# Retention's products with the streams' states on 32-wide tiles of the array, and a new order of its units

## The chip, the cores and the metric

The kernel runs on one core of a Trainium2 chip. The metric is the device time of one execution in microseconds (us). The engines named below are TensorE (PE, with PEld for its weight loads), VectorE (DVE), ScalarE (ACT), GpSimd (POOL) and SyncE (SP, which issues the weight DMAs).

## The reference

One inference step over two layers: 512 tokens of a new prompt and 8 running streams of 16 tokens, 640 tokens together, of width 1024. The change lies in the token mixer of layer 0, multi-scale retention with 8 heads (key width 128, value width 256):

```python
def retention_scan(q, k, v, s0):
    ...
    def step(s, inp):
        qi, ki, vi = inp
        scores = jnp.einsum('bnhd,bmhd->bhnm', qi, ki) * decay_in[None]
        o = (jnp.einsum('bhnm,bmhe->bnhe', scores, vi)
             + jnp.einsum('bnhd,bhde->bnhe', qi, s) * decay_q[None, :, :, None])
        s = (decay_c[None, :, None, None] * s
             + jnp.einsum('bmhd,bmhe->bhde', ki * decay_k[None, :, :, None], vi))
        return s, o
...
    o = (o - mu) * lax.rsqrt(var + GN_EPS)
    y = (jax.nn.silu(g) * o.reshape(B, L, RET_V)).astype(xn.dtype) @ w_out
```

For the prompt the state s starts at zero; each of the 8 streams has its own state s0, 128 x 256 for a head. The rest of the network (four SwiGLU feed-forward phases, stick-breaking attention, two input embeddings, norms) is untouched.

## The kernel before

All 640 tokens are processed together, in 5 token blocks of 128: four of the prompt, and block 4, which holds the 8 streams of 16 tokens side by side. Every product with a weight matrix is done in three passes of rounded parts (`mm3`, L362), in units of two PSUM banks; there are four such units, used in turn. A *use* is one filling of a unit: TensorE fills it and counts `s_fill`, VectorE reads it out and counts `s_free`. Before TensorE fills a unit it waits until the use four places earlier is free, and as `s_free` is one count, that means all uses up to that one, in the order of the list.

The list of uses of the retention phase is written out by hand in `RET_BODY` (two heads; hh is 0 or 1 in the names) and run for four steps, the last step by `RET_LAST`. Each of the five engines has its own program, which must follow this order. For a head h:

- `V`, `U`: values of the head for all tokens (L483); VectorE writes them to vn.
- `Tk`: the keys are transposed (kn). `SC`: scores of each token block with itself (sc).
- `g0`, `g1`: two projections (L362) that make the output gate sg. After each, VectorE scales (`gate`, L1398) and makes the low part of a later weight (`split`, L1200).
- `KV`: products of keys and values of the prompt's blocks, which VectorE sums to prefix states sp_ (L1408, L1411).
- `OS`: outputs of the streams' block (L543, L545): 8 matmuls, one for a stream, in which qm holds the queries of stream s in its 16 columns and zeros in the other 112; then the block's own scores.
- `OP`: outputs of the prompt's blocks (L549, L552). VectorE then takes the group norm of all outputs (bn_stats, bn_aggr, seven small steps) and writes o_n (L1442).
- `SS0`, `SS1`: what the streams' states gain (L558), four streams in each, with km the keys of stream s in its 16 rows and zeros in the other rows. VectorE adds it to s0 (`states`, L1368), ScalarE scales s0, and POOL stores it and loads the next head's.
- `q1`, `k1` (or `Q0`, `K0`): projections of the next head's queries and keys. VectorE rotates each (`turn`: four instructions, L1325 to L1331, in the middle of which ScalarE swaps the two halves, and a `split`).
- `TO0`, `TO1`: o_n is transposed (L565); VectorE multiplies it with the gate and splits it (`to`, L1357, L1359).

After two heads come `w0` to `w7`, the output projection, added to x (L1461).

All matmuls of `OS` and `SS` are fp32, which run as two instructions each (two passes).

Of the kernel before, what the change touches and what calls it, by code (L numbers as in the profile page):

```python
# [26 lines left out]
P = 128  # L27
D = 1024
KT = D // P
SEQ, STREAMS, STEP = 512, 8, 16  # L30
# [32 lines left out]
for _h in range(2):  # L63
    RET_BODY += ["q1", "TO00", "TO01", "k1"] if _h else []
    RET_BODY += [f"V{_h}", f"U{_h}", f"Tk{_h}", f"SC{_h}", f"g{_h}0", f"g{_h}1",
                 f"KV{_h}", f"OS{_h}", f"OP{_h}", f"SS{_h}0", f"SS{_h}1"]

RET_LAST = [u for u in RET_BODY if u not in ("g11", "SS10", "SS11")]
RET_LAST += ["g11", "TO10", "TO11", "SS10", "SS11"] + [f"w{d}" for d in range(KT)]
RET_BODY += ["Q0", "TO10", "TO11", "K0"] + [f"w{d}" for d in range(KT)]  # L70
# [74 lines left out]
def trunk(nc, phases, xT, pT, gains, wst, ones_d, ident_d, negtri_d, cs_d, dec_d, rmask_d, smask_d, gpow_d,  # L145
# [6 lines left out]
    with ctx:  # L152
# [29 lines left out]
        with ExitStack() as s:  # L182
# [3 lines left out]
            smask = sb("smask", [P, STREAMS], F, s)  # L186
# [4 lines left out]
            km = sb("km", [P, STREAMS, P], F, s)  # L191
            qm = sb("qm", [P, STREAMS * (P + STEP)], F, s)
# [161 lines left out]
        def _(pe):  # L354
# [96 lines left out]
            def ret(c):  # L451
# [37 lines left out]
                def body(i, uses, first=False):  # L489
                    for idx, use in enumerate(uses):  # L490
# [48 lines left out]
                        elif use[:2] == "OS":  # L539
                            pe.wait_ge(s_qm, CREDIT + h + 1)  # L540
                            pe.wait_ge(s_s0, 16 * (1) + 16 * h)
                            for s in range(STREAMS):
                                nc.tensor.matmul(f[:, 0:DV], qm[:, s * P:(s + 1) * P], s0[:, s, :],  # L543
                                                 start=s == 0, stop=False)
                            last = nc.tensor.matmul(f[:, 0:DV], sc[:, 4, :], vn[:, 4, :], start=False, stop=True)  # L545
# [8 lines left out]
                        elif use[:2] == "SS":  # L554
                            pe.wait_ge(s_km, CREDIT + h + 1)
                            half = int(use[3])
                            for s in range(4):
                                last = nc.tensor.matmul(f[:, s * DV:(s + 1) * DV], km[:, 4 * half + s, :], vn[:, 4, :],  # L558
                                                        start=True, stop=True)
# [154 lines left out]
        def _(act):  # L714
# [133 lines left out]
            def ret(c):  # L848
# [9 lines left out]
                def body(i, uses):  # L858
# [31 lines left out]
                    for hh in range(2):  # L890
                        h = 2 * i + hh
                        if hh:
                            swap(free("q1"))
                            split("q1")
                            to(0)
                            swap(free("k1"))
                            split("k1")
# [4 lines left out]
                        if not late:  # L902
                            gate(f"g{hh}1", 1)
# [5 lines left out]
                                             scale=gpow[:, h, 0:1]).then_inc(s_stp, 1)  # L909
                        act.wait_ge(s_gn, CREDIT + 7 * h + 2)  # L910
                        nc.scalar.activation(gn[:, 1, :], gn[:, 0, :], ACT.Sqrt).then_inc(s_groot, 1)
                        if late:
                            gate("g11", 1)
                        else:
                            states(hh)
                    if not last:
                        swap(free("Q0"))
                        split("Q0")
                    to(1)
                    if last:  # L920
                        states(1)
                    if not last:
                        swap(free("K0"))
                        split("K0")
# [125 lines left out]
        def _(pool):  # L1050
# [19 lines left out]
            def ret(c):  # L1070
# [21 lines left out]
                def body(i, last):  # L1092
                    for hh in range(2):
# [3 lines left out]
                        nc.gpsimd.tensor_copy(qm[:].rearrange("p (s c) -> p s c", s=STREAMS)[:, :, 0:STEP],  # L1097
                                              qf[:, SEQ:TOK].rearrange("p (s c) -> p s c", s=STREAMS)).then_inc(s_qm, 1)

                        pool.wait_ge(s_free, CREDIT + o + RET_BODY.index(f"Tk{hh}") + n_u * i + 1)  # L1100
                        nc.gpsimd.tensor_tensor(km[:], kn[:, 4, :].unsqueeze(1).to_broadcast([P, STREAMS, P]),
                                                smask[:].unsqueeze(2).to_broadcast([P, STREAMS, P]),
# [83 lines left out]
        def _(dve):  # L1186
# [128 lines left out]
            def ret(c):  # L1315
# [17 lines left out]
                def body(i, uses):  # L1333
# [36 lines left out]
                    for hh in range(2):  # L1370
                        h = 2 * i + hh
                        gk = 7 * h
                        if hh:
                            turn("q1", h)
                            to(0)
                            turn("k1", h)
# [25 lines left out]
                        if not late:  # L1402
                            gate(1)
# [401 lines left out]
```

## Time and profile before

| | |
|---|---|
| median of 3 runs | 3065.66 us (3062.18 to 3069.85) |
| profiled execution, its time | 3061.49 us |
| profiled execution, its span | 3059.6 us |
| PE busy | 2983.9 us, 98% of the span |
| DVE busy | 1358.9 us, 44% |
| ACT busy | 879.2 us, 29% |
| POOL busy | 221.9 us, 7% |
| mean granted clock of TensorE | 0.99 of full speed |

The profiled execution's time is 1.9 us more than its span, the part before the first and after the last instruction. The share of busy time is an average over the eight phases; the retention phase, about 490 to 1077 us after the start, is the one that the change touches.

### The profile page before, as it was taken

To read this page: it belongs to the slowest core of one execution; us is meant where nothing else is said; L and a number is where in the kernel's file an instruction comes from. 1 tells how busy PE (TensorE), PEld (TensorE's weight loads), DVE (VectorE), ACT (ScalarE), POOL (GpSimd) and SP (SyncE) were. 2 spreads that over 40 slices of the span, in tenths; PEclk is the share of its full clock that TensorE was granted. 3 is DMA by queue.
4 is the path that set the end of the run, shared out by engine and by line. 5 is a ranking of instruction groups with operands and counts; after the bars stand their busy time and mean duration, and the time that the engine had idled before them with its cause. 6 is when DMAs were issued, how large, how long until landed. Compare 5 with 4: busy or idle time off the path is not lost.

```text
span 3059.6 us, 48650 instructions
## 1 busy us (share of the span) xinstructions
PE 2983.9 (98%) x20094; PEld 2936.6 (96%) x20094; DVE 1358.9 (44%) x1669; ACT 879.2 (29%) x978; POOL 221.9 (7%) x191
## 2 busy tenths in 40 slices
PE   8999999999999999999999999999999989999997
PEld 7999999999999999999998999999999979999997
DVE  5334344545454643333445334345455463333344
ACT  4212123322232432221333212124434442121242
POOL 2000003111110100000011000002000010000011
PEclk9999999999999999999999999999999999999998
DMA  3222223232232222222221222223222112222221
GB/s 126 76 76 69 76 69 120 88 105 96 93 114 73 99 85 72 73 76 76 69 83 63 76 76 69 77 68 122 76 79 78 67 50 76 76 76 76 71 74 55
DMA packets 68029, 245.90 MB, mean 80 GB/s; under 512 B 7952, under 2 KB 8224, under 8 KB 66880
## 3 DMA queue, kind: packets, MB, share of 16 engines
q1 hardware_dynamic: 58608, 204.67, 20.2%
q0 software_dynamic: 9296, 39.40, 3.5%
q8 instruction: 98, 1.61, 0.2%
q14 instruction: 27, 0.22, 0.0%
HBM read 226.74 MB, written 17.30 MB: 80 GB/s over the span
## 4 chain that ended last, share of the span: by engine, by line
PE 93%; DVE 4%; ACT 1%; issue 1%; DMA 0%; POOL 0%; POOLq 0%; SPq 0%; DVEq 0%; ACTq 0%
PE ps L362 74%; PE ps L607 7%; PE ps L483 4%; PE ps L652 1%; PE ps L543 1%; PE ps L579 1%; DVE x_lo L1205 1%; PE ps L676 1%; PE ps L642 0%; PE ps L549 0%; PE ps L537 0%; PE ps L668 0%; ACT e L970 0%; PE ps L552 0%; DVE w_lo L1200 0%
## 5 line engine op out<-in xcount | busy, mean ns | idle before, releaser
L362 PE MATMUL ps<-x_hi,w_hi 128*128 128x320 f32 x3584 | 825.3, 312 | 27.3 <-DVE x_lo L1205 20.4
L362 PE MATMUL ps<-x_lo,w_hi 128*128 128x320 f32 x3584 | 819.5, 310 | 0.0
L362 PE MATMUL ps<-x_hi,w_lo 128*128 128x320 f32 x3584 | 819.2, 310 | 0.0
L727 ACT ACTIVATE w_hi<-raw 128x1024 fp32r<-128x1024 f32 (+1 forms) x386 | 402.6, 1043 | 1270.7 <-PE ps L362 1100.7
L362 PEld LDWEIGHTS ps<-x_hi,w_hi 128*128 128x128 f32 x3584 | 599.8, 188 | 34.8 <-DVE x_lo L1205 15.0
L362 PEld LDWEIGHTS ps<-x_lo,w_hi 128*128 128x128 f32 x3584 | 601.2, 188 | 0.0
L362 PEld LDWEIGHTS ps<-x_hi,w_lo 128*128 128x128 f32 x3584 | 601.0, 188 | 0.0
L1200 DVE TENSOR_TENSOR w_lo<-raw,w_hi 128x1024 fp32r<-128x1024 f32 (+1 forms) x386 | 474.1, 1228 | 97.7 <-ACT w_hi L727 86.7
L362 PE MATMUL ps<-g_hi,w_lo 128*128 128x320 f32 x1408 | 320.3, 308 | 0.0
L362 PE MATMUL ps<-g_lo,w_hi 128*128 128x320 f32 x1408 | 320.2, 308 | 0.0
L362 PE MATMUL ps<-g_hi,w_hi 128*128 128x320 f32 x1408 | 320.1, 308 | 0.0
L1276 DVE SCALAR_TENSOR_TENSOR x<-ps,x 128x640 f32 (+1 forms) x96 | 79.2, 825 | 370.1 <-PE ps L362 370.1
L362 PEld LDWEIGHTS ps<-g_hi,w_lo 128*128 128x128 f32 x1408 | 234.8, 188 | 0.0
L362 PEld LDWEIGHTS ps<-g_hi,w_hi 128*128 128x128 f32 x1408 | 234.7, 188 | 0.0
L362 PEld LDWEIGHTS ps<-g_lo,w_hi 128*128 128x128 f32 x1408 | 234.7, 188 | 0.0
L1254 DVE TENSOR_TENSOR scr<-ps,scr 128x640 f32<-128x640 f32 x88 | 72.5, 824 | 331.9 <-PE ps L362 331.5
L791 ACT ACTIVATE g_hi<-scr 128x640 f32 (+1 forms) x88 | 65.0, 739 | 533.1 <-DVE scr L1254 533.1
L1247 DVE TENSOR_TENSOR scr<-ps,rstd 128x640 f32<-128x640 f32 x88 | 72.5, 824 | 271.2 <-PE ps L362 271.1
L1060 POOL COPY ssum<-sq 128x640 f32<-128x640 f32 x9 | 9.1, 1007 | 1866.5 <-ACT sq L738 1863.7
L1063 POOL TENSOR_TENSOR ssum<-ssum,sq 128x640 f32<-128x640 f32 x63 | 113.4, 1800 | 161.7 <-ACT sq L738 160.3
L607 PE MATMUL ps<-x_hi,w_hi 128*128 128x320 f32 x384 | 120.8, 315 | 0.9 <-DVE x L1276 0.9
L607 PE MATMUL ps<-x_lo,w_hi 128*128 128x320 f32 x384 | 119.9, 312 | 0.0
(195 smaller groups left out, 3191.6 us busy)
## 6 DMA issues: line engine op xcount, KB each, us to landing
raw<-wst SPq DMA_DIRECT2D x356, 512.0 KB, 3.4
raw<-wst SPq DMA_DIRECT2D x32, 384.0 KB, 3.0
s<-st_d POOLq DMA_DIRECT2D x8, 1024.0 KB, 5.2
sts_o<-s POOLq DMA_DIRECT2D x16, 512.0 KB, 3.2
rd<-dec_d POOLq DMA_DIRECT2D x8, 640.0 KB, 4.2
kc<-kc_d POOLq DMA_DIRECT2D x8, 512.0 KB, 3.9
vc<-vc_d POOLq DMA_DIRECT2D x8, 512.0 KB, 4.7
x<-xT SPq DMA_DIRECT2D x8, 320.0 KB, 6.8
```

The source lines that it names most:

```text
L362: last = nc.tensor.matmul(out[:, h, :], a, b[:, HALF * h:HALF * (h + 1)], start=start and q == 0, stop=stop and q == 2, skip_group_check=True)
L483: last = nc.tensor.matmul(out, a, b[:, p, w], start=part == 0 and k == 0 and q == 0 and t % 2 == 0, stop=part == 1 and k == 3 and q == 2, ...
L543: nc.tensor.matmul(f[:, 0:DV], qm[:, s * P:(s + 1) * P], s0[:, s, :], start=s == 0, stop=False)
L579: return nc.tensor.matmul(z[:, z0:z0 + w], bk[rows, par, b * P:(b + 1) * P], bq[rows, par, b * P:end], start=start, stop=False, skip_group ...
L607: last = nc.tensor.matmul(ps[:, bank, 0:HALF], a, b[:, xb, cols], start=n == 0 and q == 0, stop=n == len(blocks) - 1 and q == 2)
L727: nc.scalar.activation(w_hi[:, (c["n"] + m) % 2, 0:cols], raw[:, r, 0:cols], ACT.Copy).then_inc(s_whi, 1)
L791: nc.scalar.activation(g_hi[:, 2 * i + j // 2, :], scr[:, j // 2, :], ACT.Copy).then_inc(s_ghi, 1)
L1063: nc.gpsimd.tensor_tensor(ssum[:], ssum[:], sq[:, d % 2, :], ALU.add).then_inc(s_ssum, 1)
L1200: tt(w_lo[:, p, 0:cols], raw[:, r, 0:cols], w_hi[:, p, 0:cols].bitcast(F), ALU.subtract).then_inc(s_wlo, 1)
L1247: tt(halves(t), acc(u), halves(rstd[:]), ALU.mult).then_inc(s_free, 1)
L1254: tt(halves(t), acc(u), halves(scr[:, 2 + j // 2, :]), ALU.mult).then_inc(s_free, 1)
L1276: stt(out=xd, in0=acc(u), scalar=0.5, in1=xd, op0=ALU.mult, op1=ALU.add).then_inc(s_free, 1)
```

## The change

Three things change, all in the retention phase.

1. `OS`: qm is now two columns of queries for each pair of streams. The matmul of a stream has a weight of 32 columns (its own 16, and 16 of zeros in the place of the other stream of its pair), and writes 32 rows of the unit, at row 32 * pair. There are still 8 matmuls with 256 columns each, in the order first stream of all four pairs, then second.
2. `SS`: km is now two copies of the keys (rows of even streams, rows of odd streams). The matmul of a stream takes only the 32 rows of its pair of streams. Still 8 matmuls with 256 columns each, four in each half.
3. The order of uses in a head: `KV` goes ahead of `g1`, and `q` goes ahead of `SS0` and `SS1`. VectorE's and ScalarE's programs follow: the prefix sums come ahead of `gate(1)`, and `turn(q)` ahead of `states`. In the last head only `KV` and `g1` would be concerned, and there `g1` stood behind the outputs already, so that its order stays.

```diff
 RET_BODY = []
-for _h in range(2):
-    RET_BODY += ["q1", "TO00", "TO01", "k1"] if _h else []
-    RET_BODY += [f"V{_h}", f"U{_h}", f"Tk{_h}", f"SC{_h}", f"g{_h}0", f"g{_h}1",
-                 f"KV{_h}", f"OS{_h}", f"OP{_h}", f"SS{_h}0", f"SS{_h}1"]
-
-RET_LAST = [u for u in RET_BODY if u not in ("g11", "SS10", "SS11")]
+for _h, (_q, _k) in enumerate((("q1", "k1"), ("Q0", "K0"))):
+    RET_BODY += [f"V{_h}", f"U{_h}", f"Tk{_h}", f"SC{_h}", f"g{_h}0", f"KV{_h}", f"g{_h}1", f"OS{_h}", f"OP{_h}",
+                 _q, f"SS{_h}0", f"SS{_h}1", f"TO{_h}0", f"TO{_h}1", _k]
+RET_LAST = [u for u in RET_BODY if u not in ("g11", "Q0", "SS10", "SS11", "TO10", "TO11", "K0")]
 RET_LAST += ["g11", "TO10", "TO11", "SS10", "SS11"] + [f"w{d}" for d in range(KT)]
-RET_BODY += ["Q0", "TO10", "TO11", "K0"] + [f"w{d}" for d in range(KT)]
+RET_BODY += [f"w{d}" for d in range(KT)]
 RET_STEPS = H_RET // 2
...
             rmask = sb("rmask", [P, TT, P], F, s)
-            smask = sb("smask", [P, STREAMS], F, s)
+            smask = sb("smask", [P, 2], F, s)
             gpow = sb("gpow", [P, H_RET, 2], F, s)
...
             kn = sb("kn", [P, TT, P], F, s)
-            km = sb("km", [P, STREAMS, P], F, s)
-            qm = sb("qm", [P, STREAMS * (P + STEP)], F, s)
+            km = sb("km", [P, 2, P], F, s)
+            qm = sb("qm", [P, STREAMS // 2, 2, 2 * STEP], F, s)
             rstd_t = sb("rstd_t", [P, TT], F, s)
...
                             pe.wait_ge(s_s0, 16 * (1) + 16 * h)
-                            for s in range(STREAMS):
-                                nc.tensor.matmul(f[:, 0:DV], qm[:, s * P:(s + 1) * P], s0[:, s, :],
-                                                 start=s == 0, stop=False)
-                            last = nc.tensor.matmul(f[:, 0:DV], sc[:, 4, :], vn[:, 4, :], start=False, stop=True)
+                            for odd in range(2):
+                                for pair in range(STREAMS // 2):
+                                    nc.tensor.matmul(f[32 * pair:32 * (pair + 1), 0:DV], qm[:, pair, odd, :],
+                                                     s0[:, 2 * pair + odd, :], start=odd == 0, stop=False,
+                                                     skip_group_check=True)
+                            last = nc.tensor.matmul(f[:, 0:DV], sc[:, 4, :], vn[:, 4, :], start=False, stop=True,
+                                                    skip_group_check=True)
                         elif use[:2] == "OP":
...
                             half = int(use[3])
-                            for s in range(4):
-                                last = nc.tensor.matmul(f[:, s * DV:(s + 1) * DV], km[:, 4 * half + s, :], vn[:, 4, :],
-                                                        start=True, stop=True)
+                            for odd in range(2):
+                                for pair in range(2):
+                                    rows, s = slice(64 * half + 32 * pair, 64 * half + 32 * (pair + 1)), 2 * pair + odd
+                                    last = nc.tensor.matmul(f[:, s * DV:(s + 1) * DV], km[rows, odd, :], vn[rows, 4, :],
+                                                            start=True, stop=True, skip_group_check=True)
                         elif use[:2] == "TO":
...
-                    for hh in range(2):
+                    for hh, (q, k) in enumerate((("q1", "k1"), ("Q0", "K0"))):
                         h = 2 * i + hh
-                        if hh:
-                            swap(free("q1"))
-                            split("q1")
-                            to(0)
-                            swap(free("k1"))
-                            split("k1")
                         split(f"V{hh}")
...
                         gate(f"g{hh}0", 0)
-                        if not late:
-                            gate(f"g{hh}1", 1)
...
                                              scale=gpow[:, h, 0:1]).then_inc(s_stp, 1)
+                        if not late:
+                            gate(f"g{hh}1", 1)
                         act.wait_ge(s_gn, CREDIT + 7 * h + 2)
...
                             gate("g11", 1)
+                            to(1)
+                            states(1)
                         else:
+                            swap(free(q))
+                            split(q)
                             states(hh)
-                    if not last:
-                        swap(free("Q0"))
-                        split("Q0")
-                    to(1)
-                    if last:
-                        states(1)
-                    if not last:
-                        swap(free("K0"))
-                        split("K0")
+                            to(hh)
+                            swap(free(k))
+                            split(k)
                     for d in range(KT):
...
                         apart(pool)
-                        nc.gpsimd.tensor_copy(qm[:].rearrange("p (s c) -> p s c", s=STREAMS)[:, :, 0:STEP],
-                                              qf[:, SEQ:TOK].rearrange("p (s c) -> p s c", s=STREAMS)).then_inc(s_qm, 1)
+                        by_pair = qf[:, SEQ:TOK].rearrange("p (b c) -> p b c", c=2 * STEP)
+                        nc.gpsimd.tensor_copy(qm[:, :, 0, 0:STEP], by_pair[:, :, 0:STEP])
+                        nc.gpsimd.tensor_copy(qm[:, :, 1, STEP:2 * STEP],
+                                              by_pair[:, :, STEP:2 * STEP]).then_inc(s_qm, 1)
                         pool.wait_ge(s_free, CREDIT + o + RET_BODY.index(f"Tk{hh}") + n_u * i + 1)
-                        nc.gpsimd.tensor_tensor(km[:], kn[:, 4, :].unsqueeze(1).to_broadcast([P, STREAMS, P]),
-                                                smask[:].unsqueeze(2).to_broadcast([P, STREAMS, P]),
+                        nc.gpsimd.tensor_tensor(km[:], kn[:, 4, :].unsqueeze(1).to_broadcast([P, 2, P]),
+                                                smask[:].unsqueeze(2).to_broadcast([P, 2, P]),
                                                 ALU.mult).then_inc(s_km, 1)
...
                         gk = 7 * h
-                        if hh:
-                            turn("q1", h)
-                            to(0)
-                            turn("k1", h)
-
                         use = f"V{hh}"
...
                         gate(0)
-                        if not late:
-                            gate(1)
...
                                ALU.add).then_inc(s_kvs if t < 3 else s_free, 1)
+                        if not late:
+                            gate(1)
...
                             gate(1)
+                            to(1)
+                            states(1)
                         else:
+                            turn(("q1", "Q0")[hh], h + 1)
                             states(hh)
-                    if not last:
-                        turn("Q0", 2 * i + 2)
-                    to(1)
-                    if last:
-                        states(1)
-                    if not last:
-                        turn("K0", 2 * i + 2)
+                            to(hh)
+                            turn(("k1", "K0")[hh], h + 1)
                     for d in range(KT):
...
     seen = np.stack([strict, strict & same], 1)
-    smask = a[:, None] // STEP == np.arange(STREAMS)[None, :]
+    smask = a[:, None] // STEP % 2 == np.arange(2)[None, :]
     negtri = np.stack([-(a[:, None] >= a[None, :]).astype(f32), -np.ones((P, P), f32)], 1)
```

TensorE's program at the end of a head, from the streams' outputs to the next head's keys (qm, km: masked queries and keys; s: the streams' states; o_n: normed outputs). Before:

```order
L543 MATMUL ps<-s,qm 128x256 [waits s_s0,s_qm,s_free]
L543 MATMUL ps<-s,qm 128x256 x7
L545 MATMUL ps<-vn,sc 128x256
...
L558 MATMUL ps<-vn,km 128x256 [waits s_km,s_free]
L558 MATMUL ps<-vn,km 128x256 x3
...
L362 MATMUL ps<-x_hi,w_hi 128x320 [waits s_wlo,s_free]
...
L565 MATMUL ps<-ident,o_n 128x128 [waits s_free]
L565 MATMUL ps<-ident,o_n 128x128 x4
...
L362 MATMUL ps<-x_hi,w_hi 128x320 [waits s_wlo,s_free]
```

The first row of L362 here is the queries' projection, the second the keys'. The same place after the change:

```order
L545 MATMUL ps<-s,qm 32x256 [waits s_s0,s_qm,s_free]
L545 MATMUL ps<-s,qm 32x256 x7
L548 MATMUL ps<-vn,sc 128x256
...
L362 MATMUL ps<-x_hi,w_hi 128x320 [waits s_wlo,s_free]
...
L565 MATMUL ps<-vn,km 128x256 [waits s_km,s_free]
L565 MATMUL ps<-vn,km 128x256 x3
...
L572 MATMUL ps<-ident,o_n 128x128 [waits s_free]
L572 MATMUL ps<-ident,o_n 128x128 x4
...
L362 MATMUL ps<-x_hi,w_hi 128x320 [waits s_wlo,s_free]
```

The queries' projection moved ahead of the states' update, so that the use four places ahead of the keys' projection, for which its s_free waits, is now the first half of the update.

VectorE's program behind the normed outputs, before:

```order
L1442 TENSOR_SCALAR o_n<-ps,mv,gn 128x256 x4
L1368 TENSOR_TENSOR s<-s,ps 128x1024 [waits s_fill] x2
L1325 TENSOR_TENSOR scr<-ps,rd 128x640 [waits s_rd,s_fill]
L1327 TENSOR_TENSOR qf<-scr,cs 128x640 [waits s_free]
L1329 TENSOR_TENSOR scr<-scr,cs 128x640 [waits s_swap]
L1331 TENSOR_TENSOR qf<-qf,scr 128x640 [waits s_rt]
L1200 TENSOR_TENSOR w_lo<-raw,w_hi 128x1024 [waits s_whi]
L1357 TENSOR_TENSOR scr<-ps,sg 128x640 [waits s_ylo,s_gate,s_fill]
```

And after the change:

```order
L1438 TENSOR_SCALAR o_n<-ps,mv,gn 128x256 x4
L1326 TENSOR_TENSOR scr<-ps,rd 128x640 [waits s_rd,s_fill]
L1328 TENSOR_TENSOR qf<-scr,cs 128x640 [waits s_free]
L1330 TENSOR_TENSOR scr<-scr,cs 128x640 [waits s_swap]
L1332 TENSOR_TENSOR qf<-qf,scr 128x640 [waits s_rt]
L1201 TENSOR_TENSOR w_lo<-raw,w_hi 128x1024 [waits s_whi]
L1369 TENSOR_TENSOR s<-s,ps 128x1024 [waits s_fill] x2
L1358 TENSOR_TENSOR scr<-ps,sg 128x640 [waits s_ylo,s_gate,s_fill]
```

The states' update moved behind the queries' rotation and the split of a weight.

## Rows read from the trace of the kernel before

**Rows 1.** The page: engines' busy time, and the chain that ended last.

```profile
PE 2983.9 (98%) x20094; PEld 2936.6 (96%) x20094; DVE 1358.9 (44%) x1669; ACT 879.2 (29%) x978; POOL 221.9 (7%) x191
...
PE 93%; DVE 4%; ACT 1%; issue 1%; DMA 0%; POOL 0%; POOLq 0%; SPq 0%; DVEq 0%; ACTq 0%
```

**Rows 2.** Waits of PE, 480 to 1060 us: total us, times, longest.

```profile
PE ps L362 <- DVE o_n L1442: 5.2, 7, 0.8
```

**Rows 3.** Timeline of PE, third head: start us, us, instruction, [idle before <- releaser].

```profile
683.44 3.62 PE L543 MATMUL ps<-s,qm 128*128 128x256 f32 x16
686.90 0.59 PE L545 MATMUL ps<-vn,sc 128*128 128x256 f32 x2
...
690.35 3.62 PE L558 MATMUL ps<-vn,km 128*128 128x256 f32 x16
694.75 0.56 PE L362 MATMUL ps<-x_hi,w_hi 128*128 128x320 f32 x2 [0.78 <-DVE o_n L1442]
...
701.89 1.25 PE L565 MATMUL ps<-ident,o_n 128*128 128x128 f32 x10
702.90 0.54 PE L362 MATMUL ps<-x_hi,w_hi 128*128 128x320 f32 x2
```

**Rows 4.** Timeline of DVE, third head.

```profile
684.60 1.34 DVE L1411 TENSOR_TENSOR sp_<-ps,sp_ 128x256 f32<-128x256 f32 x3
...
696.35 2.34 DVE L1368 TENSOR_TENSOR s<-s,ps 128x1024 f32<-128x1024 f32 x2
702.21 0.83 DVE L1325 TENSOR_TENSOR scr<-ps,rd 128x640 f32<-128x640 f32 x1 [3.52 <-PE ps L362]
...
707.34 0.82 DVE L1357 TENSOR_TENSOR scr<-ps,sg 128x640 f32<-128x640 f32 x1
...
712.07 0.82 DVE L1325 TENSOR_TENSOR scr<-ps,rd 128x640 f32<-128x640 f32 x1
```

**Rows 5.** Groups of PE by form: count | busy us, mean ns | idle before.

```profile
L543 PE MATMUL ps<-s,qm 128*128 128x256 f32 x128 | 28.9, 379 | 0.0
```

**Rows 6.** Timeline of PE, logits on two 64-row tiles, attention phase.

```profile
2115.25 2.74 PE L579 MATMUL ps<-bq,bk 64*128 64x256 f32 x20
2117.92 0.86 PE L642 MATMUL ps<-bqs,kc 128*128 128x32 f32 x6
```

**Rows 7.** Groups by form of the same logits, 2115.2 to 2117.7 us.

```profile
L579 PE MATMUL ps<-bq,bk 64*128 64x256 f32 x4 | 1.4, 425 | 0.0
L579 PE MATMUL ps<-bq,bk 64*128 64x128 f32 x8 | 1.3, 284 | 0.0
L579 PE MATMUL ps<-bq,bk 64*128 64x512 f32 x4 | 1.2, 590 | 0.0
L579 PE MATMUL ps<-bq,bk 64*128 64x384 f32 x4 | 1.0, 483 | 0.0
```

**Rows 8.** Windows: length, engines' busy us (instructions), granted clock, DMA share, GB/s.

```profile
499.90:503.40 3.50, 1.28 (x10) 1.19 (x10) 1.99 (x4) 0.00 (x0) 1.50 (x2) 1.00 0.42 150
503.40:506.80 3.40, 3.33 (x15) 3.33 (x16) 2.92 (x5) 2.36 (x3) 1.54 (x2) 0.50 0.00 0
...
1616.10:1619.50 3.40, 1.14 (x6) 0.89 (x6) 3.37 (x4) 0.65 (x2) 1.99 (x2) 1.00 0.00 0
1619.50:1629.80 10.30, 7.00 (x23) 6.20 (x24) 9.15 (x9) 4.60 (x6) 4.15 (x2) 0.50 0.17 51
...
2488.00:2494.00 6.00, 3.04 (x20) 2.77 (x20) 4.38 (x8) 2.66 (x4) 2.21 (x2) 1.00 0.26 89
```

**Rows 9.** Windows of L483 alone: the values of heads 0 and 1 (PE, PEld).

```profile
503.47:519.41 15.94, 15.94 (x120) 15.89 (x120) 0.90 0.21 67
563.39:577.87 14.48, 14.48 (x120) 14.40 (x120) 1.00 0.23 78
```

**Rows 10.** Timeline of PE and DVE, end of the last head.

```profile
1047.87 0.53 PE L362 MATMUL ps<-y_hi,w_hi 128*128 128x320 f32 x2 [0.33 <-issue]
...
1046.94 0.83 DVE L1359 TENSOR_TENSOR y_lo<-scr,y_hi 128x640 fp32r<-128x640 f32 x1 [0.80 <-ACT y_hi L874]
```

## The prediction

> **What bounds the kernel now.** I read the page first: PE is busy 98% of the span, DVE 44%, and the chain that ended last lies on PE for 93% [rows 1]. So an instruction taken off PE is worth its time, but only where PE then finds its next unit free. The change touches the retention phase alone, so I read next PE's waits there: the one that repeats is 5.2 us in 7 waits of a projection (L362) for o_n (L1442), one for each head but the last [rows 2]. Then I laid PE's and DVE's timelines of the third head side by side; the heads repeat within a tenth of a us. To be seen there: OS takes 683.44 to 686.90, 3.46 us; OP ends, and SS begins, at 690.35; SS also issues for 3.46 us, and the queries' projection q starts at 694.75, after 0.78 us for o_n; q ends at 701.89, the two transposes TO take 1.01 us, and the keys' projection k starts at 702.90 [rows 3]. DVE meanwhile starts to rotate the queries at 702.21 and is through with that and with a weight's split at 707.34 [rows 4]; nobody on PE waits for it.
>
> **OS on 32 columns.** 16 passes (two for each of 8 matmuls) of 256 columns take 3.46 us now, 0.216 us each [rows 3], in all 8 heads (128 passes, 28.9 us) [rows 5]. The new form has the same 16 passes, on four column tiles. If the four run side by side, each has four passes of its own: 4 x 0.216 = 0.87 us. If they don't, it stays at 3.46. No row here has a tile of 32 columns. The nearest is the logits of the attention phase, on two tiles of 64 rows: 20 passes with 4 x 256 + 8 x 128 + 4 x 512 + 4 x 384 = 5632 columns [rows 7], which at 0.216 us for 256 columns would take 4.75 us one after the other; they take 2.67 us from their first start to the next group's [rows 6], so 1.78 times as fast, near the 2 that two tiles can give, entry and exit included. So independent tiles do overlap here, in fp32 as well, and I take the lower end with 0.2 us for going into tiles and out: x = 1.1 us, bounds 0.87 and 3.66. The saving in the path is 3.46 - 1.1 = 2.36 us a head.
>
> The Trainium skill's page "TensorEngine Tiling (Array Packing)" gives up to 4 times for a dimension of 32 under Theoretical Speedup, which no run here shows; by it OS and SS both would shrink to an estimated 0.87 us. The same page, under PSUM Bottleneck, warns that tiles speed up TensorE but not the reading of PSUM; that speaks against this change, and the next part finds it so in the rows.
>
> **SS, and the order.** SS gets shorter too: two 32-row tiles in each half, so 3.46 us becomes at most 1.73 and perhaps 0.87, plus 0.2. But look what follows it. Four places ahead of k stands now SS0, so k may not start before DVE has added the first half of the states' update. DVE comes to that only after o_n, the rotation of q and the split: `states` now stands behind `turn(q)`. From the rows: q's end at 701.89 to the end of rotation and split at 707.34 is 5.45 us [rows 3, 4], which holds two exchanges with ScalarE that the order doesn't change; one half of `states` takes 1.21 us (2.34 for two that overlap a little) [rows 4]; I add 0.13 us until PE starts. So k starts 5.45 + 1.21 + 0.13 = 6.79 us after q's end, where it started 1.01 after it. PE has only SS and TO to do in that time, 1.1 to 1.9 and 1.0 us: it stands for 3.9 to 4.7 us in each of seven heads. SS's saving is thereby worth nothing.
>
> Sum from OP's end to k's start: before 702.90 - 690.35 = 12.55 us; after 7.14 (q) + 6.79 = 13.93, so 1.38 us more, although the wait for o_n is gone (q now covers it: o_n is ready 694.75 - 690.35 = 4.4 us behind OP's end, q takes 7.14). With OS: 1.38 - 2.36 = -0.98 us a head, 7 x -0.98 = -6.9 us. In the last head no q or k follows; OS gives -2.36, SS nothing: w0 starts at 1047.87, when the first y_lo is done (1046.94 + 0.83), and PE would only wait longer there [rows 10]. Together -9.2 us, or 8x - 18.0 for any x.
>
> **Edits at nothing.** KV ahead of g1 moves the prefix sums, which end at 685.94 [rows 4]; with OS shorter by 2.36 us OP would come to need them near 685.8, so in the old place they would just have bound; in the new they lie under g1. POOL's smaller km and two copies for qm lie under V and under the rotation; s0's stores and load start some 7 us later in a head, but have k and V, 7.1 and 14.5 us [rows 3, 9], and more until the next OS. No DMA is added. While k runs, DVE still has states' second half and `to`, 1.13 and 4.73 us (707.34 to 712.07 [rows 4]), and k takes 7.1: V and w0 find their units and y_lo ready.
>
> **The clock.** This is the cost that the change adds unasked. After a stretch with PE busy 1.28 of 3.50 us the granted clock fell to half (1.2 GHz) for the next 3.4 us; after 1.14 of 3.40 us busy it was half for 10.3 us; a stretch with 3.04 of 6.00 us busy passed at the full 2.4 GHz [rows 8]. The values of head 0, which hold the first of these, took 15.94 us against 14.48 in head 1: 1.46 us [rows 9]. The new wait for k is of the kind of the first two: about 2.5 of 6.8 us busy, the idle part in one piece. Bounds: nothing, or twice 1.46 where the half clock lasts longer. I take 1.46 for each of the seven and half of it at the last head's longer wait: 7 x 1.46 + 0.7 = 10.9 us.
>
> The Trainium skill ("TensorE: Matmul & The Clock Gate", Part 1) states that activity releases the throttle and idling brings it back; the rows agree, and it is the rule by which a change that only takes work off PE can lose.
>
> **Sum.** -9.2 + 10.9 = +1.7 us: no change that can be told. A measurement here tells about 0.3%, 9.2 us. The profiled execution, 3061.5 us, becomes 3063.2; it lay 4.2 us below the median of the three runs, by which it would be 3067.4. I put 3065.
>
> **The rivals.**
> *The clock holds.* For it: 3.04 of 6.00 us busy did not bring it down. Against: the other two rows, which are nearer to 2.5 of 6.8. Then -9.2 us, 3052 to 3056: at the edge of faster.
> *No wait at k, the tiles pay in full* (the "4 times" above). Against: the order of s_free is one count and the DVE rows leave no slack. Per head -2.36 - (4.40 - 1.07) = -5.7, seven times, and -2.4: -42 us, 3020 to 3024.
> *Column tiles don't overlap* (the slower side). Place: OS, at 3.66 us. Then 8 x 3.66 - 18.0 = +11.3, with the clock +22: 3073 to 3084. With the clock's 10.9 it decides from x = 2.0 on, that is where four tiles run hardly faster than two. For it: column tiles, unlike the row tiles in the rows, each need a moving stream over all 128 rows.
> *The clock's half rate lasts twice as long* at each wait, as in the 10.3 us row: +20.4 instead of 10.9, so +11 us, 3073 to 3077.
>
> **How the numbers follow.** Forecast 0.55 (its own range 3056 to 3074), clock holds 0.15, full gain 0.04, column tiles alone 0.13, long half clock 0.13. Faster: 0.04 and somewhat over half of the clock's 0.15 = 0.14. Slower: 0.13 + 0.13 = 0.26. Same: 0.60. The range leaves out the full gain and the upper half of the slower cases: 3053 to 3079.
>
> **What the profile would show.** Right: the 32-column matmuls issue in about 1.1 us a head; PE's list of waits has projections waiting for the states' update (`s`) seven times, 3.9 to 4.7 us each, and none for o_n; the granted clock of the keys' projection is below full in most heads, and that projection takes 8 to 9 us, not 7.1. Wrong: a wait at k under 3 us (a step of DVE's chain is faster than read), the 32-column matmuls over 2 us, or k at full clock.

## The result, and the profile after

The changed kernel takes 3074.92 us (median of 17 runs, 3069.38 to 3079.24), the kernel before beside it 3066.21 us (17 runs, 3060.38 to 3070.10): a ratio of 1.0029, with an interval of 1.0022 to 1.0037. So the change costs 6.7 to 11.3 us, about 8.7. The time lies in the predicted range, but the forecast was that no change could be told, and one is told: it is slower. The profiled execution took 3072.36 us, 10.9 more than that of before.

The page of the changed kernel, against [rows 1]: busy time and the chain that ended last.

```profile
PE 2967.6 (97%) x20094; PEld 2918.4 (95%) x20094; DVE 1367.5 (45%) x1669; ACT 878.4 (29%) x978; POOL 206.1 (7%) x199
...
PE 93%; DVE 3%; ACT 1%; issue 1%; POOL 0%; DMA 0%; POOLq 0%; DVEq 0%; ACTq 0%; SPq 0%
```

PE is busy for 16 us less than before, in a span that is 11 us longer. Where it waits, 480 to 1060 us, against [rows 2] (total us, times, longest):

```profile
PE ps L362 <- DVE s L1369: 29.5, 7, 4.3
...
PE ps L362 <- issue: 2.7, 1, 2.7
PE ps L553 <- DVE sp_ L1405: 0.5, 1, 0.5
```

The seven waits for o_n are gone, and seven waits of 4.2 us for the states' update stand in their place. PE's timeline of the third head, against [rows 3]; OS is now L545, SS L565, TO L572:

```profile
686.12 1.07 PE L545 MATMUL ps<-s,qm 128*32 128x256 f32 x16
687.12 0.70 PE L548 MATMUL ps<-vn,sc 128*128 128x256 f32 x2
...
697.81 1.16 PE L565 MATMUL ps<-vn,km 32*128 32x256 f32 x16
698.90 1.31 PE L572 MATMUL ps<-ident,o_n 128*128 128x128 f32 x10
704.51 0.85 PE L362 MATMUL ps<-x_hi,w_hi 128*128 128x320 f32 x2 [4.30 <-DVE s L1369]
...
713.18 0.28 PE L483 MATMUL ps<-w_hi,x_hi 128*128 128x256 f32 x1
```

From OS's start to the next group's it is 687.12 - 686.12 = 1.00 us, where it was 3.46. SS takes 1.09, where it was 3.46. The keys' projection then starts 6.70 us behind q's end (704.51 - 697.81), after 4.30 us of idling, and its first pair of matmuls alone lasts 0.85 us, not 0.54. DVE in the same stretch, against [rows 4]:

```profile
698.04 0.82 DVE L1326 TENSOR_TENSOR scr<-ps,rd 128x640 f32<-128x640 f32 x1 [1.28 <-PE ps L362]
...
702.03 1.22 DVE L1201 TENSOR_TENSOR w_lo<-raw,w_hi 128x1024 fp32r<-128x1024 f32 x1
703.17 2.35 DVE L1369 TENSOR_TENSOR s<-s,ps 128x1024 f32<-128x1024 f32 x2
```

The update stands behind rotation and split, and its first half ends just before 704.51. Windows of the changed kernel (columns as in [rows 8]): the third head's keys' projection in its two parts, the stretch about the start of the fourth head's (763.54), and the start of w0 in the last head.

```profile
704.50:708.00 3.50, 3.49 (x13) 3.50 (x14) 2.29 (x3) 2.82 (x3) 1.03 (x2) 0.51 0.52 195
708.00:713.18 5.18, 5.18 (x37) 5.18 (x36) 1.84 (x3) 0.74 (x1) 0.99 (x4) 1.00 0.52 186
762.50:769.40 6.90, 5.86 (x22) 5.87 (x23) 4.89 (x6) 3.56 (x4) 1.07 (x2) 0.51 0.61 228
1052.70:1056.10 3.40, 3.40 (x15) 3.40 (x14) 2.73 (x3) 1.29 (x2) 0.00 (x0) 0.51 0.02 5
```

In the third head the granted clock is half, 1.2 GHz, for 3.4 us from k's start, so k takes 8.67 us (713.18 - 704.51) instead of 7.12. In the fourth head it is half for 6.8 us, from 0.9 us before k's start, and k takes 9.78 us. From the first values matmul of head 0 to that of head 7, the stretch which holds the seven waits, the windows are, first before, then after:

```profile
503.47:1003.99 500.52, 491.73 (x3328) 477.43 (x3328) 258.88 (x396) 137.20 (x153) 69.34 (x65) 1.00 0.28 97
```

```profile
504.98:1009.67 504.69, 472.31 (x3327) 456.44 (x3328) 261.14 (x397) 137.03 (x154) 56.85 (x73) 0.96 0.28 95
1009.67:1051.93 42.26, 39.11 (x299) 36.76 (x298) 22.83 (x43) 13.52 (x15) 1.21 (x2) 1.00 0.25 84
1051.93:1083.43 31.50, 29.93 (x192) 29.70 (x193) 24.83 (x23) 17.09 (x22) 11.18 (x9) 0.95 0.25 91
```

PE does 19 us less in those 500 us and needs 4.17 us more; the mean granted clock went from 1.00 to 0.96.

### The profile page after: what moved, and what is told of

The parts are those of the page before. It is cut to its first block, busy times and chain, and to the rows that moved or that the text cites. A ratio compares the mean times of both kernels' runs of the same rounds, so it can differ in the third digit from the quotient of the medians.

```text
span 3070.7 us, 48658 instructions
## 1 busy us (share of the span) xinstructions
PE 2967.6 (97%) x20094; PEld 2918.4 (95%) x20094; DVE 1367.5 (45%) x1669; ACT 878.4 (29%) x978; POOL 206.1 (7%) x199
## 4 chain that ended last, share of the span: by engine, by line
PE 93%; DVE 3%; ACT 1%; issue 1%; POOL 0%; DMA 0%; POOLq 0%; DVEq 0%; ACTq 0%; SPq 0%
PE ps L362 76%; PE ps L614 7%; PE ps L483 4%; PE ps L659 1%; PE ps L586 1%; DVE x_lo L1206 1%; PE ps L683 1%; PE ps L649 1%; PE ps L553 0%; DVE w_lo L1201 0%; PE ps L675 0%; PE ps L537 0%; ACT e L969 0%; PE ps L556 0%; PE ps L383 0%
## 5 line engine op out<-in xcount | busy, mean ns | idle before, releaser
L362 PE MATMUL ps<-x_hi,w_hi 128*128 128x320 f32 x3584 | 831.4, 313 | 52.5 <-DVE s L1369 29.5
L362 PE MATMUL ps<-x_lo,w_hi 128*128 128x320 f32 x3584 | 823.7, 311 | 0.0
L362 PE MATMUL ps<-x_hi,w_lo 128*128 128x320 f32 x3584 | 822.5, 311 | 0.0
L362 PEld LDWEIGHTS ps<-x_hi,w_hi 128*128 128x128 f32 x3584 | 605.5, 190 | 59.3 <-issue 20.8
L362 PEld LDWEIGHTS ps<-x_lo,w_hi 128*128 128x128 f32 x3584 | 605.8, 190 | 0.0
L362 PEld LDWEIGHTS ps<-x_hi,w_lo 128*128 128x128 f32 x3584 | 605.6, 190 | 0.0
L362 PE MATMUL ps<-g_hi,w_hi 128*128 128x320 f32 x1408 | 320.0, 307 | 0.0
L362 PE MATMUL ps<-g_hi,w_lo 128*128 128x320 f32 x1408 | 320.0, 307 | 0.0
L362 PE MATMUL ps<-g_lo,w_hi 128*128 128x320 f32 x1408 | 319.8, 308 | 0.0
L362 PEld LDWEIGHTS ps<-g_hi,w_hi 128*128 128x128 f32 x1408 | 234.9, 187 | 0.0
L362 PEld LDWEIGHTS ps<-g_lo,w_hi 128*128 128x128 f32 x1408 | 234.8, 187 | 0.0
L362 PEld LDWEIGHTS ps<-g_hi,w_lo 128*128 128x128 f32 x1408 | 234.8, 187 | 0.0
```

Source lines behind the costliest of these rows:

```text
L362: last = nc.tensor.matmul(out[:, h, :], a, b[:, HALF * h:HALF * (h + 1)], start=start and q == 0, stop=stop and q == 2, skip_group_check=True)
```

## The experiments

Each kernel's stretches, read in the same way from its own trace, in us: *seven heads* from head 0's first values matmul to head 7's; *last head* from there to w0; *w0 on* to the next stage's first matmul; *attention* from the first to the last matmul of the attention phase's projections; *at 1.2 GHz* how much of the seven heads the granted clock was half.

| kernel | seven heads | last head | w0 on | attention | at 1.2 GHz |
|---|---|---|---|---|---|
| before | 500.52 | 43.88 | 29.36 | 406.29 | 3.3 |
| before, again | 500.88 | 43.90 | 29.35 | 411.00 | 3.4 |
| changed | 504.69 | 42.26 | 31.50 | 410.96 | 35.8 |
| changed, again | 506.69 | 42.26 | 31.50 | 412.86 | 41.0 |
| tiles alone | 498.91 | 42.34 | 32.11 | 406.79 | 27.3 |
| order alone | 514.00 | 43.82 | 29.36 | 406.59 | 17.1 |
| wait filled | 496.22 | 42.26 | 29.36 | 406.30 | 6.8 |
| early states | 465.79 | 42.44 | 30.71 | 406.22 | 6.1 |
| early states, again | 464.51 | 42.47 | 29.35 | 411.03 | 3.4 |
| early states, full width | 492.10 | 43.81 | 29.36 | 406.57 | 3.5 |
| early states, OS alone | 476.05 | 42.26 | 29.36 | 404.61 | 3.4 |
| early states, later split | 464.98 | 42.39 | 29.36 | 406.27 | 3.4 |

**Both kernels again**, unedited, one run each.

> The kernel before, unchanged, for a second profile. Theory (the waits and clock falls at the keys' projections, 3.4 us in seven heads, are only part of the 8.7 us; the rest is where TensorE's half-rate stretches happen to fall in the other phases, and the late start of the retention phase): in this profile the start of the retention phase and the attention phase differ from the first profile of before by 1 us or more each. Rival (the rest is the change's own, everywhere): every phase repeats the first profile of before within 0.5 us.

> The changed kernel, unchanged, for a second profile. Theory: the seven heads take again 3 to 5 us more than before, with the wait for the states' update at 4.1 to 4.3 us and a clock fall at each; the attention phase differs from the first profile of after by 1 us or more. Rival: the attention phase again takes 4 to 5 us more than in before's profiles.

Measured: 3067.35 and 3075.87 us, 8.5 apart. The seven heads grew by 5.81 us this time (500.88 to 506.69), a little more than the 3 to 5 expected. The start of the retention phase differed by 0.81 us between the two profiles of before (head 0 at 503.47 and 504.28), under the expected 1. The attention phase, whose code the change doesn't touch, took 4.7 us longer in the second profile of before than in the first, so a difference of one pair of profiles there can't be put down to the change.

**Tiles alone**: the kernel before with the new OS and SS and their operands, in the old order of units.

```diff
-                            for s in range(STREAMS):
-                                nc.tensor.matmul(f[:, 0:DV], qm[:, s * P:(s + 1) * P], s0[:, s, :],
...
+                                    nc.tensor.matmul(f[32 * pair:32 * (pair + 1), 0:DV], qm[:, pair, odd, :],
...
-                                last = nc.tensor.matmul(f[:, s * DV:(s + 1) * DV], km[:, 4 * half + s, :], vn[:, 4, :],
...
+                                    last = nc.tensor.matmul(f[:, s * DV:(s + 1) * DV], km[rows, odd, :], vn[rows, 4, :],
```

> The 32-wide tiles of OS and SS in the old order of units. Theory (tiles work, four at a time; what is lost is lost by the order and by the clock): OS takes 1.1 us instead of 3.46, the queries' projection still starts 4.4 us behind OP's end, as it waits for the normed outputs, so that the wait grows from 0.8 to about 3.2 us; -2.36 us a head, 8 heads, -19 us; the clock falls at some of these seven waits, +5 to +11 us. Sum 8 to 14 us faster than before. Rival (the tiles themselves cost something elsewhere, which the prediction missed): less than 4 us faster, or slower.

Measured: 3064.21 us, ratio 0.9996 (0.9987 to 1.0005): no change. The theory missed by its 8 us and more. The rival's time came true, but not by tiles that don't pay: its waits of PE are

```profile
PE ps L362 <- DVE o_n L1451: 21.8, 7, 3.2
...
PE ps L553 <- DVE sp_ L1420: 3.0, 8, 0.5
```

By the changed kernel's rows tiles take 2.46 us off OS and 2.37 off SS, 33.8 us in seven heads. Of these 1.6 arrived. The waits for o_n grew from 5.2 us [rows 2] to 21.8, and those for sp_, 2.6 us in the seven heads, are new: 19.2 together. The granted clock was half for 24 us more: in five of the seven heads the queries' projection behind the wait took 8.46 to 9.89 us instead of 7.14, 9.8 us together. With the 1.6 that makes 30.6, most of the 33.8.

**Order alone**: the changed kernel with the products at full width, as they were.

```diff
 RET_BODY += [f"V{_h}", f"U{_h}", f"Tk{_h}", f"SC{_h}", f"g{_h}0", f"KV{_h}", f"g{_h}1", f"OS{_h}", f"OP{_h}",
              _q, f"SS{_h}0", f"SS{_h}1", f"TO{_h}0", f"TO{_h}1", _k]
...
-                                    nc.tensor.matmul(f[32 * pair:32 * (pair + 1), 0:DV], qm[:, pair, odd, :],
...
+                                nc.tensor.matmul(f[:, 0:DV], qm[:, s * P:(s + 1) * P], s0[:, s, :],
```

> The new order of units with full-width OS and SS. Theory: the keys' projection starts 6.79 us behind the queries' end, 13.93 us behind OP's end instead of 12.55: +1.38 us in seven heads, +9.7 us; the wait for the states' update is 6.79 - 1.01 - 3.46 = 2.3 us, and the clock falls at some of them, 0 to +8 us. Sum 10 to 18 us slower than before. Rival (the order is harmless, the tiles cost): within 4 us of before, with no wait over 1 us at the keys' projection.

Measured: 3078.20 us, ratio 1.0051 (1.0037 to 1.0064), 15.6 us slower, as expected. Its row of the same wait:

```profile
PE ps L362 <- DVE s L1360: 14.0, 7, 2.1
```

The order by itself loses, though its waits are half as long, since SS at full width fills the other half with work. Seven heads take 13.5 us more. In four of them k is 1.5 us longer, at half clock (8.66 to 8.68 us), 6.2 us together; that leaves 7.3, or 1.04 a head, where the prediction has 1.38 a head for the order. In the other three k takes 7.14 us behind the same wait.

**The wait filled**: the changed kernel, with 20 matmuls of no use ahead of the second transposition in seven heads. They write into the unit that TO then overwrites; nothing is left out.

```diff
+                            if j == 1 and not (uses is RET_LAST and hh == 1):
+                                for _ in range(4):
+                                    for t in range(TT):
+                                        nc.tensor.matmul(f[:, t * P:(t + 1) * P],
+                                                         o_n[:, t * DV + j * P:t * DV + (j + 1) * P], ident[:],
+                                                         start=True, stop=True)
```

> The changed kernel with 20 useless matmuls (128 columns each, four times what TO1 transposes) put ahead of TO1's transposes in the first seven heads, into the place that these then overwrite; some 4.1 us of work for TensorE, in the wait of 4.1 to 4.3 us for the states' update. Theory (the wait itself costs what its length costs in the path, and the clock fall after it 1.6 to 1.8 us more): the keys' projection starts when it did, 6.8 us behind the queries' end, but at the full clock and takes 7.1 to 7.3 us; 7 x 1.7 = 12 us back, so 0 to 6 us faster than before and 9 to 14 us faster than the changed kernel. Rival (the excess over the prediction has another cause than the clock at this wait): like the changed kernel, 7 to 11 us slower than before.

Measured: 3061.99 us, ratio 0.9985 (0.9975 to 0.9996): 4.6 us faster than before, and so some 13 us faster than the same kernel without the useless work, as expected. By the table 8.5 to 10.5 us of that lie in the seven heads. Another 2.1 lie from w0 on, where nothing was filled and the clock held in this profile. PE's timeline of its third head:

```profile
693.49 1.16 PE L565 MATMUL ps<-vn,km 32*128 32x256 f32 x16
694.58 0.77 PE L578 MATMUL ps<-ident,o_n 128*128 128x128 f32 x5
695.18 4.63 PE L574 MATMUL ps<-ident,o_n 128*128 128x128 f32 x40
...
700.18 0.55 PE L362 MATMUL ps<-x_hi,w_hi 128*128 128x320 f32 x2
...
707.32 0.28 PE L483 MATMUL ps<-w_hi,x_hi 128*128 128x256 f32 x1
```

k starts 6.69 us behind q's end, as without the filling (6.70), but takes 7.14 us instead of 8.67. So the longer k comes from the idling ahead of it, by way of the clock, and not from a later start. In six of the seven heads the period, from a head's first values matmul to the next head's, is 0.9 to 1.6 us shorter than before, 7.4 us in all. The remaining one is 3.1 us longer: a gap of 2.45 us at 797.34 us to which the trace gives no releaser, and half clock behind it.

**Early states**: the changed kernel, with VectorE's two additions of the states' update moved ahead of all but the first instruction of q's rotation.

```diff
-                def rot(n, h, part, fill, free):
+                def rot(n, h, part, fill, free, between=lambda: None):
...
                     dve.wait_ge(s_free, CREDIT + free)
+                    between()
                     tt(out[:], scr[:, 0, :], cs[:, 0, :], ALU.mult).then_inc(s_rt, 1)
...
-                            turn(("q1", "Q0")[hh], h + 1)
-                            states(hh)
+                            turn(("q1", "Q0")[hh], h + 1, lambda: states(hh))
```

> The changed kernel with one move on VectorE: the two additions of the states' update stand right behind the first of the four instructions that rotate the queries (the one that frees the queries' unit), ahead of the other three and of the weight's split. Theory (the keys' projection waits for nothing but VectorE's order): it starts 0.32 + 0.86 + 1.21 + 0.13 = 2.5 us behind the queries' end instead of 6.8, the wait falls to some 0.4 us, the clock holds; per head 9.64 us from OP's end to the keys' projection instead of 12.55, and 2.36 for OS: -5.3 us, seven heads, -37; the last head gives 0. Sum 30 to 38 us faster than before. Rival (VectorE is the next bound: the weight split and the gating come later, and values or output projection wait for them): half of it, 12 to 25 us faster, with new waits of 1 to 3 us a head at the values or at w0.

Measured: 3027.65 us, ratio 0.9877 (0.9861 to 0.9894), 37.7 us faster than before, as expected, and 47 faster than the changed kernel. DVE in its third head, and then PE:

```profile
686.89 0.82 DVE L1326 TENSOR_TENSOR scr<-ps,rd 128x640 f32<-128x640 f32 x1 [1.28 <-PE ps L362]
687.84 2.35 DVE L1370 TENSOR_TENSOR s<-s,ps 128x1024 f32<-128x1024 f32 x2
690.11 0.82 DVE L1329 TENSOR_TENSOR qf<-scr,cs 128x640 f32<-128x640 f32 x1
```

```profile
686.66 1.16 PE L565 MATMUL ps<-vn,km 32*128 32x256 f32 x16
687.75 1.31 PE L572 MATMUL ps<-ident,o_n 128*128 128x128 f32 x10
689.19 0.56 PE L362 MATMUL ps<-x_hi,w_hi 128*128 128x320 f32 x2
```

The update starts 0.09 us behind SS's end (687.75), and k starts 2.53 us behind q's end instead of 6.70. The wait for s has gone, and with it nearly all half clock in the seven heads.

**Early states at full width**: the same move, OS and SS as in the kernel before (the edit is that of "order alone" on top).

> The same move on VectorE, with the full-width OS and SS of the kernel before. Theory (only where TensorE never waits are the tiles worth their time): from OP's end to the keys' projection 7.14 + 3.46 + 1.01 = 11.6 us instead of 12.55, -0.94 us in seven heads, so 5 to 8 us faster than before, and 25 to 32 us slower than the same with tiles. Rival (the tiles are worth little in any order): within 8 us of the version with tiles.

Measured: 3057.64 us, ratio 0.9967 (0.9955 to 0.9979), 10 us faster: a little more than expected. By the difference to early states the tiles are worth 30 us here; against the second measurement of early states, below, it is 24 by the ratios. Expected were 25 to 32. In the old order they were worth nothing that could be told.

**Early states, OS alone on tiles**: SS, km and smask as before.

```diff
-                                    last = nc.tensor.matmul(f[:, s * DV:(s + 1) * DV], km[rows, odd, :], vn[rows, 4, :],
-                                                            start=True, stop=True, skip_group_check=True)
+                            for s in range(4):
+                                last = nc.tensor.matmul(f[:, s * DV:(s + 1) * DV], km[:, 4 * half + s, :], vn[:, 4, :],
+                                                        start=True, stop=True)
```

> The version with the early states' update, in which only OS keeps its 32-wide tiles; SS (and km) is at full width again. Theory (with no wait at the keys' projection each tile product is worth its own time on TensorE): OS 2.36 us in eight heads, 19 us faster than the full-width version (0.9967 of before), so about 0.990 to 0.991 of before; the other 11 to 14 us up to the version with both (0.9877) are SS's: 2.37 us less 0.4 of the wait that is left, in seven heads. Rival (the gain of the tiles comes nearly all from one of the two): within 4 us of the version with both, or of the one with neither.

Measured: 3038.96 us, ratio 0.9918 (0.9905 to 0.9932), where 0.990 to 0.991 was expected; the upper end of that lies in the interval. In the seven heads OS gives 492.10 - 476.05 = 16.1 us and SS 476.05 - 465.79 = 10.3 us: both count once DVE is in time. In the last head OS gives 1.55 us (43.81 - 42.26).

**A later split in the last head**, on top of early states, and early states again beside it.

```diff
                             tt(halves(sg[:, j, :]), acc(u(use)), halves(rstd[:]), ALU.mult).then_inc(s_free, 1)
-                            split(use)
+                            if now:
+                                split(use)
...
                         if late:
-                            gate(1)
+                            gate(1, False)
                             to(1)
+                            split("g11")
                             states(1)
```

> The kernel with early states, and in the last head VectorE makes the gated outputs of the second half before the weight split of g11, which no unit of the retention needs so soon. Theory that the last head lost its share by the wait of the first output projection w0 for y_lo: VectorE comes to y_lo 1.2 to 1.5 us earlier, the wait of 2.7 us becomes 1.2 to 1.5, and the clock may stay at 2.4 GHz behind it, so 1.3 to 2.9 us less than early states, ratio to before 0.9866 to 0.9873. Rival, that w0 waits for something else (a weight's split, ScalarE): the wait stays above 2.3 us and the time is that of early states.

> The kernel with early states again, beside the one with the later split, for a comparison on one chip: ratio to before 0.987 to 0.989, wait of w0 2.7 us.

Measured: 3028.29 us, ratio 0.9882 (0.9862 to 0.9903), against 3030.95 us, 0.9889 (0.9869 to 0.9909): no difference that can be told. The wait of w0 stayed at 2.61 us, so the theory for it fell, and ScalarE's timeline shows what w0 waits for:

```profile
1007.58 1.06 ACT L734 ACTIVATE w_hi<-raw 128x1024 fp32r<-128x1024 f32 x1 [4.64 <-PE ps L362]
1008.65 1.28 ACT L886 ACT_TABLE_LOAD   x1
1009.95 0.74 ACT L886 ACTIVATE sg<-sg 128x640 f32<-128x640 f32 x1
1010.59 0.72 ACT L881 ACTIVATE y_hi<-scr 128x640 fp32r<-128x640 f32 x1
```

From the release of g11 ScalarE rounds a weight, loads a table, makes the gate's sigmoid and only then y_hi; DVE's y_lo, for which w0 waits, follows that. VectorE's split stood beside this chain, not on it.

## Why the prediction was right and wrong

**OS and SS: right.** 1.00 and 1.09 us; x = 1.1 was taken. Tiles of 32 columns run side by side, so the rival without overlap is out.

**The wait that takes the place of the one removed: right in place, number and size.** Seven waits for s, 4.2 us, k 6.70 us behind q's end for a forecast 6.79. That it is VectorE's order and nothing else is shown: early states removes it. It is what the Trainium skill warns of ("TensorEngine Tiling (Array Packing)", PSUM Bottleneck): tiles speed up TensorE and not the engines that empty PSUM. The runs agree: the tiles gave nothing that can be told in the old order, and 24 to 30 us where VectorE reads SS's result in time; the way out here was the order of VectorE's instructions.

**The clock's price: the step that failed.** I took 1.46 us for each of seven waits, from one row of head 0, and half of it at w0, 10.9 us in all. Head by head, k took 7.12 us in all seven heads before. In the first profile of the changed kernel it took 8.5 to 8.7 us in five heads and 9.4 and 9.8 in two; in the second 8.65 to 8.7 in three and 9.5 to 9.9 in four. The longer ones are those in which half clock lasted 6.8 us and not the 3.4 of the row that I had priced. So the clock took 12.6 and 14.9 us at the seven k's, 1.80 and 2.13 a head, and with w0 (below) 14.7 and 17.0 where 10.9 was forecast. The rival of a half clock twice as long was thus right at two waits and at four of seven, not at each; that its 3073 to 3077 us holds the result is in part luck. The rival in which the clock holds is out: all fourteen waits of the two profiles have half clock at them. Without the clock the seven heads gained 8.4 and 9.1 us (4.17 - 12.6, 5.81 - 14.9), somewhat more than the 6.9 of the forecast; the six filled heads say the same with -7.4 us.

**The last head: mis-sized too.** Forecast were -2.36 for OS and +0.7 for the clock, -1.66. Up to w0 only 1.62 of the 2.36 arrived. I had missed that in this head no g1 stands between KV and OS, so that OP now waits for the prefix sums. PE's rows of this head, before and then after, with the start of w0:

```profile
1032.34 0.60 PE L545 MATMUL ps<-vn,sc 128*128 128x256 f32 x2
...
1033.63 0.60 PE L552 MATMUL ps<-sp_,qf 128*128 128x256 f32 x2
```

```profile
1035.60 0.70 PE L548 MATMUL ps<-vn,sc 128*128 128x256 f32 x2
1036.75 1.10 PE L553 MATMUL ps<-vn,sc 128*128 128x256 f32 x4 [0.46 <-DVE sp_ L1405]
1037.69 0.59 PE L556 MATMUL ps<-sp_,qf 128*128 128x256 f32 x2
...
1051.93 0.53 PE L362 MATMUL ps<-y_hi,w_hi 128*128 128x320 f32 x2 [2.69 <-issue]
```

From the block's own scores to OP's first product with sp_ it is 2.09 us instead of 1.29, and these 0.80 cover the 0.74 that is missing. No run moved KV in this head to try it. SS's saving did turn into idling ahead of w0, as forecast: 2.69 us, where it was 0.33 [rows 10]. I had priced the clock behind that wait at a half of 1.46, and from w0 on it took 2.14 us more in both profiles of the changed kernel; 0.61 of that is a longer wait at the end of the phase (1.57 us for 0.96). So +0.5 in place of -1.66. This price is no fixed one: seven of the profiles have this wait of 2.6 to 2.7 us, and behind three of them (wait filled, early states again, later split) the stretch took 29.35 or 29.36 us, as before.

**The sum.** These terms put the change at 4.17 - 1.62 + 2.14 = +4.7 us in one profile and +6.3 in the other, where +1.7 was forecast. Measured are 6.7 to 11.3. Against the mean of the two, 5.5, some 1 to 6 us stay open. Attention took 411.0 and 412.9 us in the two profiles of the changed kernel and 404.6 to 411.0 in the other ten, by how much of it ran at half clock, with the same code; whether the change makes the longer form more frequent, two profiles can't tell. The granted clocks of all runs hint at it: 0.981 in the mean of the 17 runs of the changed kernel and 0.988 of 49 runs of before, by their spans an estimated 119 and 75 us at half clock. Of these 44 more, 36 and 41 lie in the seven heads and from w0 on. That leaves 3 to 8 us elsewhere, worth an estimated 1 to 3 us at what attention shows (4.7 us for 13.6 more at half clock in the two profiles of before). What starts them stays open. And "no change" was too sure a name for a sum of -9.2 and +10.9: I let 9.2 us count as what a measurement tells, and these runs tell 2 to 3 us, which is a quarter of either term.

## What to carry to other kernels

Before a unit on TensorE is made shorter or moved, list what the other engines do between its end and the release of the buffer that the next unit needs; if that chain doesn't shrink, the saving is a wait, and the wait costs clock besides. A move on TensorE needs the same move in VectorE's program: two instructions placed behind one, instead of behind five, turned +9 us into -34 to -38. A wait of a few us that can't be removed can be worth filling, as it was here, even with matmuls that compute nothing.

## What the runs showed of the hardware

- Useless work made a kernel faster: with 4.6 us of matmuls in each of seven waits of 4.2 us it took some 13 us less of 3075, 8.5 to 10.5 of them in the seven heads by the profiles.
- Whether the clock falls behind a wait of 2.7 us isn't settled by the wait. The two profiles of early states have it at w0 with the same instructions; the window right behind it, first in the one, then in the other:

```profile
1011.70:1015.20 3.50, 3.40 (x14) 3.43 (x15) 2.70 (x4) 0.74 (x1) 0.00 (x0) 0.56 0.19 76
```

```profile
1011.20:1014.70 3.50, 3.40 (x23) 3.43 (x24) 2.70 (x4) 0.74 (x1) 0.00 (x0) 1.00 0.17 68
```

  In the first, 14 passes ran in 3.5 us at a granted clock of 0.56, in the second 23 at 1.00; w0 on took 30.71 and 29.35 us. Counted over the profiles, half clock stood at or right behind all 14 waits of 4.1 to 4.3 us (changed), 5 of 7 of 3.1 us (tiles alone), 4 of 7 of 2.6 to 2.7 us (w0), 4 of 7 of 1.9 to 2.1 us (order alone) and none of the 14 of 0.7 to 0.8 us (before).
- Sixteen fp32 passes of 256 columns on four tiles took 1.00 us (columns) and 1.09 us (rows) where 3.46 was needed at full width, 3.5 and 3.2 times as fast, with the way into tiles and out included.
